# Issuing the next block's K, V and Q projections between the score and value steps of the attention stage

## The chip, the cores and the metric

The kernel runs on all eight cores of one Trainium2 chip. Each core takes half of one of four sequences (2,048 tokens of its own and, for the upper half, the 2,048 tokens before them), and no core talks to another. The metric is the device time of the slowest core in microseconds.

## What is computed

One layer of a decoder trunk. Cut to what matters here:

```python
h = rmsnorm(x) * g
qa, ka, va, za, qg, kg, vg, glr, zg, gate_a, gate_b = split(h @ w_in)
# branch A: three head groups of 8 heads x 64, (window, dilation) = (128,1), (512,4), (2048,16)
q, k = rotary(head_rmsnorm(qa)), rotary(head_rmsnorm(ka))
o, m, l = banded_softmax_attention(q, k, va)    # per group, in each residue class mod the dilation
att = merge of the three groups, weighted by their softmax denominators
y_a = (att * silu(za)) @ w_att_proj
# branch B: chunked gated linear attention
y_b = (gla(qg, kg, vg, glr) * silu(zg)) @ w_gla_proj
x = x + (sigmoid(gate_a) * y_a + sigmoid(gate_b) * y_b) @ w_out
x = x + (p @ w_ple) * sigmoid(rmsnorm(x) * g_ple @ w_ple_gate)
```

## The kernel before, in words

The program is a chain of stages with a barrier between them: normalise and transpose x into `hTo`/`hTh`; the dilated attention (the stage that is changed); the gated linear attention; the gates; the output projection with the per-layer embedding. Only the attention stage matters here. Instructions are written out in program order; each engine runs its own in that order, and `Sched` puts a semaphore wait ahead of an instruction where a tile that it reads or writes was last touched by another engine. So where a call stands in the Python text sets its place in every engine's queue.

The attention stage runs the three head groups one after the other, dilation d = 16, 4 and 1. In each residue class the tokens fall into blocks of 128; the first block of a class is a halo block (it gives keys and values to its successor and has no queries). d = 16 has 16 classes of one halo and one full block, so halo and full blocks alternate; d = 4 has 4 classes of one halo and four full blocks; d = 1 has one halo and 16 full blocks. That makes 69 blocks, 48 of them full.

The loop at L591 is a software pipeline over blocks. Iteration i does, in this order:

- `stageA` for block i (L432): eight matmuls of 512 columns for K (L438), eight for V (L443) and, if it is no halo, eight for Q (L452), into a ring of three PSUM banks. Behind K and behind Q stands `norm_early` (L393): ACT writes the squares (L396) and a copy (L397) to SBUF. Behind V stands the ACT copy of V (L446). In d = 1, two loads on SP's queue fetch the results of the other two groups (L459).
- `stageC` for block i-2 (L498), if that is a full block. `scores2(0)` writes two mask matmuls (L512, L514) and eight 64-row score matmuls (L521, L524) into banks 4 and 5, and ACT takes their exponentials into `PT` (L530). Then, as `mid`, stands `stageB` of block i-1. Then come `pv2(0,0)`, `scores2(1)`, `pv2(0,1)`, `pv2(1,0)` and `pv2(1,1)`; each `pv2` is four matmuls of 65 columns (L538, L540) that need one exponential. At the end, for d = 16 and 4, DVE and ACT copy the sums out (L553, L554) and SP stores them; for d = 1, DVE adds the three groups and divides (L559, L561, L564, L565), PE transposes the result (L571) and DVE copies it to `uaT` (L573).
- `stageB` for block i-1 (L477), inside stageC or, where stageC is left out, right after stageA: PE transposes the normalised K and Q (L487), DVE copies kT out of bank 3 (L495) and ACT copies qT (L493). Both write the key of bank 3, so the second waits for the first.
- `stageA2` for block i (L463): the norm and rotary of K and Q, step by step in turn. DVE reduces the squares (L411), ACT takes Ln and Exp (L413, L415), DVE scales (L416), multiplies by gains (L418), and does the rotary (L424, L426, L428); POOL scales the other 48 columns (L420). Both tiles of each ring of two (`sqs`, `tmpn`) are in use for one full block.
- `pf.pump(2)`: two steps of the next stage's weight load, each a load on SP's queue into one of three staging tiles and an ACT conversion (L245). Each group has 24 steps, so its first 12 iterations have two each.

## Time and profile before

| what | value |
| --- | --- |
| time, median of 3 runs | 1829.97 us (1824.03 to 1912.02) |
| time of the profiled execution | 1831.18 us |
| its span on the slowest core (core 6) | 1829.7 us |
| spans of the eight cores | 1807.3 to 1829.7 us |
| PE, DVE, ACT, POOL busy | 1361.0, 961.6, 848.9, 140.5 us |
| attention stage in that span | from 113 to about 876 us |

The span is the time between the first and the last instruction of the slowest core; 1.5 us of the measured time lie outside it. A row of the timeline gives the start in us, the busy time, engine, line, operation, how many instructions were merged, and in brackets how long the engine had been idle and what ended that. Matmuls are pipelined, so eight that start within 1.73 us show 1.9 us busy. "PEclk" is the granted TensorE clock as a share of 2.4 GHz; 0.50 is 1.2 GHz.

Of the kernel before, what the change touches and what calls it, by code (L numbers as in the profile page):

```python
# [9 lines left out]
AF = mybir.ActivationFunctionType  # L10
# [123 lines left out]
def build_program(debug=False, stop_after=99):  # L134
    nc = bass.Bass("TRN2", target_bir_lowering=False)
    S = Sched(nc)
# [137 lines left out]
    def group_w_steps(loader, gidx, eng):  # L274
# [25 lines left out]
        out=ang, in0=posf.to_broadcast([128, NB, 8]), in1=invt.unsqueeze(1).to_broadcast([128, NB, 8]), op=ALU.mult))  # L300
# [59 lines left out]
    def hsrc(L0, n, step, c):  # L360
        src, s = (hTh, L0) if L0 < T else (hTo, L0 - T)
        return src[:, c, s:s + (n - 1) * step + 1:step]
# [3 lines left out]
    Wsel = {}  # L366
# [26 lines left out]
    def norm_early(ps_key, ps):  # L393
        sk, sqs = sqs_r.next()
        tk, raw = tmpn_r.next()
        S.op("act", [ps_key], [sk], lambda: nc.scalar.activation(out=sqs, in_=ps, func=AF.Square))  # L396
        S.op("act", [ps_key], [tk], lambda: nc.scalar.activation(  # L397
            out=raw.rearrange("p h e -> p (h e)"), in_=ps, func=AF.Copy))
        return (sk, sqs, tk, raw)
# [32 lines left out]
    def stageA(d, blk):  # L432
        r, B, halo, bid = blk
        L0 = r + d * 128 * B
        info = {"blk": blk, "halo": halo}
        kb, kbank = pring.next()
        for c in range(8):
            S.op("pe", [Wsel["key"]], [kb], lambda: nc.tensor.matmul(  # L438
                kbank, lhsT=hsrc(L0, 128, d, c), rhs=Wsel["k"][:, c, :], start=(c == 0), stop=(c == 7)))
        info["kearly"] = norm_early(kb, kbank)  # L440
        vb, vbank = pring.next()
        for c in range(8):
            S.op("pe", [Wsel["key"]], [vb], lambda: nc.tensor.matmul(  # L443
                vbank, lhsT=hsrc(L0, 128, d, c), rhs=Wsel["v"][:, c, :], start=(c == 0), stop=(c == 7)))
        Vk, Vt = V_r.next()
        S.op("act", [vb, "Vinit"], [Vk], lambda: nc.scalar.activation(  # L446
            out=Vt[:, :, 0:64], in_=vbank.rearrange("p (h e) -> p h e", e=64), func=AF.Copy))
        info["V"] = (Vk, Vt)
        if not halo:
            qb, qbank = pring.next()  # L450
            for c in range(8):
                S.op("pe", [Wsel["key"]], [qb], lambda: nc.tensor.matmul(  # L452
                    qbank, lhsT=hsrc(L0, 128, d, c), rhs=Wsel["q"][:, c, :], start=(c == 0), stop=(c == 7)))
            info["qearly"] = norm_early(qb, qbank)
            if d == 1:
                J0 = B - 16
                for dd in (4, 16):
                    nk_, nt_ = nat_r[dd].next()
                    S.dma("sp", nk_, [], [nk_], nt_.rearrange("p b e -> p (b e)"), scr[dd][J0 * 128:(J0 + 1) * 128, :])  # L459
                    info["nat%d" % dd] = (nk_, nt_)  # L460
        return info

    def stageA2(info):  # L463
        bid = info["blk"][3]
# [30 lines left out]
                S.op("dve", [bk], [ok, bk], lambda: nc.vector.tensor_copy(out=o, in_=pvw[:, w]))  # L495
            info["kT" if w == 0 else "qT"] = (ok, o)

    def stageC(d, info, prev, mid=None):  # L498
        r, B, halo, bid = info["blk"]
        Bo = B - 16 // d  # L500
        J = Bo
        kTk, kT = info["kT"]
        qTk, qT = info["qT"]
        Vk, Vt = info["V"]
        pkTk, pkT = prev["kT"]
        pVk, pV = prev["V"]
        msk = mask4h if prev["halo"] else mask4

        def scores2(st):
            xb, xbank = sring[d].next()  # L510
            yb, ybank = sring[d].next()
            S.op("pe", ["const"], [xb], lambda: nc.tensor.matmul(  # L512
                xbank, lhsT=ident, rhs=msk, start=True, stop=False, skip_group_check=True))
            S.op("pe", ["const"], [yb], lambda: nc.tensor.matmul(  # L514
                ybank, lhsT=ident, rhs=msk, start=True, stop=False, skip_group_check=True))
            for pi in range(2):
                hp = 2 * st + pi
                for (kk, ktile, kkey) in ((0, pkT, pkTk), (1, kT, kTk)):
                    reg = slice((2 * pi + kk) * 128, (2 * pi + kk + 1) * 128)
                    last = (pi == 1 and kk == 1)  # L520
                    S.op("pe", [kkey, qTk], [xb], lambda: nc.tensor.matmul(  # L521
                        xbank[:, reg], lhsT=ktile[0:64, hp, :], rhs=qT[0:64, hp, :], start=False, stop=last,
                        skip_group_check=True))
                    S.op("pe", [kkey, qTk], [yb], lambda: nc.tensor.matmul(  # L524
                        ybank[:, reg], lhsT=ktile[64:128, hp, :], rhs=qT[64:128, hp, :], start=False, stop=last,
                        skip_group_check=True))
            res = []
            for (bk_, bank_) in ((xb, xbank), (yb, ybank)):
                Pk, PT = PT_r.next()
                S.op("act", [bk_], [Pk], lambda: nc.scalar.activation(out=PT, in_=bank_, func=AF.Exp, scale=0.125))  # L530
                res.append((Pk, PT))
            return res

        def pv2(st, which, Pk, PT):
            for pi in range(2):
                h = 2 * (2 * st + pi) + which
                reg = PVb[h // 4][:, (h % 4) * 65:(h % 4) * 65 + 65]
                S.op("pe", [Pk, pVk], ["PV%d" % (h // 4)], lambda: nc.tensor.matmul(  # L538
                    reg, lhsT=PT[:, (2 * pi) * 128:(2 * pi + 1) * 128], rhs=pV[:, h, :], start=True, stop=False))
                S.op("pe", [Pk, Vk], ["PV%d" % (h // 4)], lambda: nc.tensor.matmul(  # L540
                    reg, lhsT=PT[:, (2 * pi + 1) * 128:(2 * pi + 2) * 128], rhs=Vt[:, h, :], start=False, stop=True))

        r0 = scores2(0)
        if mid is not None:
            mid()
        pv2(0, 0, *r0[0])
        r1 = scores2(1)
        pv2(0, 1, *r0[1])
        pv2(1, 0, *r1[0])
        pv2(1, 1, *r1[1])  # L550
        if d != 1:
            ok_, ot = ost_r.next()
            S.op("dve", ["PV0"], [ok_], lambda: nc.vector.tensor_copy(out=ot[:, 0, :], in_=PVb[0][:, 0:260]))  # L553
            S.op("act", ["PV1"], [ok_], lambda: nc.scalar.activation(out=ot[:, 1, :], in_=PVb[1][:, 0:260], func=AF.Copy))  # L554
            row0 = (512 * Bo + r) if d == 4 else r
            S.dma("sp", ok_, [ok_], [ok_], scr[d][row0:row0 + 127 * d + 1:d, :], ot.rearrange("p b e -> p (b e)"))
            return
        for hb in range(2):
            S.op("dve", ["PV%d" % hb, info["nat4"][0]], ["pmA"], lambda: nc.vector.tensor_tensor(  # L559
                out=pmA[:, hb, :], in0=PVb[hb][:, 0:260], in1=info["nat4"][1][:, hb, :], op=ALU.add))  # L560
            S.op("dve", ["pmA", info["nat16"][0]], ["pmA"], lambda: nc.vector.tensor_tensor(  # L561
                out=pmA[:, hb, :], in0=pmA[:, hb, :], in1=info["nat16"][1][:, hb, :], op=ALU.add))
        pm4 = pmA.rearrange("p b (h e) -> p (b h) e", e=65)
        S.op("dve", ["pmA"], ["rl"], lambda: nc.vector.reciprocal(out=rl, in_=pm4[:, :, 64]))  # L564
        S.op("dve", ["pmA", "rl"], ["uab"], lambda: nc.vector.tensor_tensor(  # L565
            out=uab, in0=pm4[:, :, 0:64], in1=rl.to_broadcast([128, 8, 64]), op=ALU.mult))
        bk, bank = trbank
        pv = bf_view(bank)[:, 0:512].rearrange("p (c t) -> p c t", t=128)
        flat = uab.rearrange("p h e -> p (h e)")
        for c in range(4):  # L570
            S.op("pe", ["uab", "const"], [bk], lambda: nc.tensor.transpose(  # L571
                out=pv[:, c, :], in_=flat[:, c * 128:(c + 1) * 128], identity=ident))
        S.op("dve", [bk], ["uaT"], lambda: nc.vector.tensor_copy(out=uaT[:, :, J * 128:(J + 1) * 128], in_=pv))  # L573

    for gidx, (d, gi) in enumerate(GROUPS):
# [13 lines left out]
        L = blocks[d]  # L589
        infos = [None] * len(L)  # L590
        for i in range(len(L) + 2):  # L591
            if i < len(L):
                infos[i] = stageA(d, L[i])
            doB = (lambda: stageB(infos[i - 1])) if 0 <= i - 1 < len(L) else None
            if 0 <= i - 2 < len(L) and not infos[i - 2]["halo"]:
                stageC(d, infos[i - 2], infos[i - 3], mid=doB)
            elif doB is not None:
                doB()
            if i < len(L):
                stageA2(infos[i])  # L600
            pf.pump(2)
# [465 lines left out]
```

How the kernel before makes its waits and increments, by code:

```python
    def _need(self, eng, toks):  # L44
        best = {}
        for t in toks:
            if t is None:
                continue
            k, v = t
            if v > best.get(k, 0):
                best[k] = v
        for k, v in best.items():
            if eng == "pe" and k == "E_pe":
                continue
            if self.waited.get((eng, k), 0) >= v:
                continue
            self.E[eng].wait_ge(self.sems[k], v)
            self.waited[(eng, k)] = v
            self.nwait += 1
# [17 lines left out]
    def op(self, eng, reads, writes, fn):  # L77
        self.deps(eng, reads, writes)
        inst = fn()
        k = "E_" + eng
        self.cnt[k] += 1
        inst.then_inc(self.sems[k], 1)
        self.commit((k, self.cnt[k]), reads, writes)
        self.ninst += 1
# [1 line left out]
    def dma(self, q, slot, reads, writes, out, in_):  # L86
        self.deps(q, reads, writes)
        k = "D_" + slot
        self._sem(k)
        inst = self.E[q].dma_start(out=out, in_=in_)
        self.cnt[k] += 16
        inst.then_inc(self.sems[k], 16)
        self.commit((k, self.cnt[k]), reads, writes)
        self.ninst += 1
# [1 line left out]
    def pe_drain(self):  # L96
        v = self.cnt["E_pe"]
        if v > self.waited.get(("pe", "E_pe"), 0):
            self.E["pe"].wait_ge(self.sems["E_pe"], v)
            self.waited[("pe", "E_pe")] = v
            self.nwait += 1
```

### The profile page before, as it was taken

The page shows a single profiled execution, that of the slowest core. Times are in us where ns is not written, and L with a number is a line of the kernel's source. Part 1 is how long each engine was busy: PE and PEld are TensorE (multiplying, and loading weights), DVE is VectorE, ACT ScalarE, POOL GpSimd, SP SyncE. Part 2 cuts the span into 40 slices and gives each one's busy share as a digit, 9 for nine tenths or more (in the row PEclk, how much of TensorE's full clock was granted, in tenths as well). Part 3 has the DMA queues.
Part 4 walks back from the last instruction along what each step waited for, and adds up shares of the span by engine and source line. Part 5 has one row for each costly group of instructions (what it writes and reads, how often), then busy time and mean ns, then how long its engine had stood idle before and what let it go on. Part 6 is the DMA issues. An engine that isn't in the chain of part 4 may idle for free.

```text
span 1829.7 us, 29535 instructions; the slowest of 8 cores (1807.3 to 1829.7 us)
## 1 busy us (share of the span) xinstructions
PE 1361.0 (74%) x9184; PEld 730.8 (40%) x9184; DVE 961.6 (53%) x2187; ACT 848.9 (46%) x1782; POOL 140.5 (8%) x142
## 2 busy tenths in 40 slices
PE   1367788767878777776299998888496999935886
PEld 1234444433434333332155556655242444412332
DVE  3556666656557476676245555555243333334544
ACT  3665545445555455443055555665272121104564
POOL 0011211211112111111000000000000000000000
PEclk9999989988889788887599999999698999977998
DMA  5932200012110121000300000000652000064231
GB/s 148 293 117 57 63 10 7 10 30 44 56 44 13 53 59 42 20 24 7 92 1 1 1 1 1 2 1 1 185 184 92 1 1 1 1 206 150 93 115 59
DMA packets 44412, 104.63 MB, mean 57 GB/s; under 512 B 6720, under 2 KB 15168, under 8 KB 44256
## 3 DMA queue, kind: packets, MB, share of 16 engines
q1 hardware_dynamic: 41952, 94.34, 17.5%
q0 software_dynamic: 2304, 8.39, 1.3%
q8 instruction: 76, 1.25, 0.3%
q14 instruction: 80, 0.66, 0.1%
HBM read 90.06 MB, written 12.65 MB: 56 GB/s over the span
## 4 chain that ended last, share of the span: by engine, by line
PE 55%; issue 12%; DVE 11%; DMA 10%; ACT 10%; DVEq 0%; SPq 0%; ACTq 0%; POOL 0%; POOLq 0%
PE bank L883 6%; PE bank L438 6%; PE bank L879 4%; PE bank L443 4%; DMA sb<-w_in 4%; PE bank L847 4%; PE bank L686 3%; PE bank L712 3%; PE bank L452 3%; PE bank L976 3%; ACT sb L530 3%; DMA sb<-xs 2%; PE bank L930 2%; DVE sb L411 2%; PE bank L663 2%
## 5 line engine op out<-in xcount | busy, mean ns | idle before, releaser
L438 PE MATMUL bank<-sb,sb 128*128 128x512 bf16 x552 | 183.1, 491 | 7.1 <-POOL sb L390 3.1
L420 POOL TENSOR_TENSOR sb<-sb,sb 128x384 bf16<-128x384 f32 x117 | 130.9, 1135 | 613.0 <-PE bank L438 241.1
L443 PE MATMUL bank<-sb,sb 128*128 128x512 bf16 x552 | 142.8, 405 | 0.0
L883 PE MATMUL bank<-sb,sb 128*128 128x512 bf16 x512 | 122.6, 383 | 14.4 <-DVE sb L227 14.4
L712 PE MATMUL bank<-sb,sb 128*128 128x512 bf16 x512 | 118.0, 379 | 20.2 <-ACT sb L657 20.2
L530 ACT ACTIVATE sb<-bank 128x512 bf16<-128x512 f32 x192 | 104.7, 604 | 39.5 <-PE bank L540 22.5
L886 ACT ACTIVATE sb<-bank 128x512 f32<-128x512 f32 x64 | 38.2, 597 | 168.3 <-PE bank L883 163.4
L396 ACT ACTIVATE sb<-bank 128x512 f32<-128x512 f32 x117 | 69.4, 593 | 82.5 <-PE bank L438 35.8
L418 DVE TENSOR_TENSOR sb<-sb,sb 128x128 f32<-128x128 f32 x117 | 105.0, 929 | 2.4 <-DVE sb L418 0.3
L424 DVE TENSOR_TENSOR sb<-sb,sb 128x64 f32<-128x64 f32 x468 | 100.4, 253 | 9.3 <-DVE sb L424 0.6
L438 PEld LDWEIGHTS bank<-sb,sb 128*128 128x128 bf16 x552 | 72.8, 141 | 80.4 <-issue 61.3
L538 PE MATMUL bank<-sb,sb 128*128 128x65 bf16 x384 | 52.1, 202 | 70.8 <-ACT sb L530 69.5
L416 DVE TENSOR_TENSOR sb<-sb,sb 128x512 f32<-128x512 f32 x117 | 76.6, 689 | 52.2 <-ACT sb L415 52.2
L847 PE MATMUL bank<-sb,sb 128*128 128x512 bf16 x384 | 85.8, 385 | 23.2 <-DVE sb L227 20.8
L777 ACT ACTIVATE sb<-sb,sb 128x256 bf16<-128x256 f32 x124 | 63.0, 508 | 83.3 <-DVE sb L775 42.3
L443 PEld LDWEIGHTS bank<-sb,sb 128*128 128x128 bf16 x552 | 71.7, 130 | 69.0 <-issue 28.9
L487 PE MATMUL bank<-sb,sb 128*128 128x128 bf16 x468 | 40.8, 231 | 75.5 <-DVE sb L428 75.2
L879 PE MATMUL bank<-sb,sb 128*128 128x512 bf16 x384 | 93.5, 379 | 2.2 <-DVE sb L851 2.2
L452 PE MATMUL bank<-sb,sb 128*128 128x512 bf16 x384 | 90.7, 379 | 0.0
L340 PE MATMUL bank<-sb,sb 128*128 128x128 bf16 x256 | 32.4, 307 | 77.8 <-DVE sb L332 76.7
L411 DVE TENSOR_REDUCE sb<-sb 128x8 f32<-128x512 f32 x117 | 75.3, 676 | 20.5 <-ACT sb L396 12.7
L245 ACT ACTIVATE sb<-sb,sb 128x512 bf16<-128x512 f32 (+2 forms) x80 | 57.5, 719 | 60.8 <-DMA sb<-w_in 57.5
(138 smaller groups left out, 2531.4 us busy)
## 6 DMA issues: line engine op xcount, KB each, us to landing
sb<-xs SPq DMA_DIRECT2D x48, 512.0 KB, 6.6
sb<-w_in SPq DMA_DIRECT2D x96, 256.0 KB, 3.8
sb<-w_in SPq DMA_DIRECT2D x32, 512.0 KB, 5.1
out<-sb POOLq DMA_DIRECT2D x16, 512.0 KB, 3.2
scr<-sb SPq DMA_DIRECT2D x32, 130.0 KB, 1.9
sb<-scr SPq DMA_DIRECT2D x32, 130.0 KB, 2.2
sb<-w_pb SPq DMA_DIRECT2D x8, 512.0 KB, 4.4
sb<-w_out SPq DMA_DIRECT2D x8, 512.0 KB, 5.1
```

The lines of the kernel that those rows point to most:

```text
L411: lambda: S.op("dve", [sk], [qk_], lambda: nc.vector.tensor_reduce(out=ssq, in_=sqs.rearrange("p (h e) -> p h e", e=64), axis=AX.X, op=ALU ...
L418: lambda: S.op("dve", [tk], [k16], lambda: nc.vector.tensor_tensor(out=t16, in0=raw[:, :, 0:16], in1=gb[:, 0:16].unsqueeze(1).to_broadcast ...
L420: lambda: S.op("pool", [tk], [ok], lambda: nc.gpsimd.tensor_tensor(out=on[:, :, 16:64], in0=raw[:, :, 16:64], in1=gb[:, 16:64].unsqueeze(1 ...
L424: steps.append(lambda i=i, a=a, b=b: S.op("dve", [k16], [rk], lambda: nc.vector.tensor_tensor(out=rt[:, i], in0=a, in1=b, op=ALU.mult)))
L438: S.op("pe", [Wsel["key"]], [kb], lambda: nc.tensor.matmul(kbank, lhsT=hsrc(L0, 128, d, c), rhs=Wsel["k"][:, c, :], start=(c == 0), stop=( ...
L443: S.op("pe", [Wsel["key"]], [vb], lambda: nc.tensor.matmul(vbank, lhsT=hsrc(L0, 128, d, c), rhs=Wsel["v"][:, c, :], start=(c == 0), stop=( ...
L452: S.op("pe", [Wsel["key"]], [qb], lambda: nc.tensor.matmul(qbank, lhsT=hsrc(L0, 128, d, c), rhs=Wsel["q"][:, c, :], start=(c == 0), stop=( ...
L530: S.op("act", [bk_], [Pk], lambda: nc.scalar.activation(out=PT, in_=bank_, func=AF.Exp, scale=0.125))
L712: S.op("pe", [KV], [vb], lambda: nc.tensor.matmul(vbank, lhsT=hs[c], rhs=Wvg[:, c, half * 512:(half + 1) * 512], start=(c == 0), stop=(c = ...
L847: S.op("pe", [wk], [zb], lambda: nc.tensor.matmul(zbank, lhsT=Wz[:, c, fc * 128:(fc + 1) * 128], rhs=hTo[:, c, tok], start=(c == 0), stop= ...
L879: S.op("pe", [wk], [yb], lambda: nc.tensor.matmul(ybank, lhsT=Wp[:, c, cols], rhs=src[:, c, tok], start=(c == 0), stop=(c == nk - 1)))
L883: S.op("pe", [gk2], [gb2], lambda: nc.tensor.matmul(gbank2, lhsT=Wg[:, c, cols], rhs=hTo[:, c, tok], start=(c == 0), stop=(c == 7)))
```

## The change

`stageA` no longer issues its matmuls; it returns three functions that do. `stageC` takes four fillers in place of the one `mid`: K, V and Q of block i and then `stageB` of block i-1, which moves from behind `scores2(0)` to behind `pv2(1,1)`. Where there is no stageC the four run one after the other, which is the order as before. No instruction is added or removed.

```diff
@@ stageA
-        kb, kbank = pring.next()
-        for c in range(8):
-            S.op("pe", [Wsel["key"]], [kb], lambda: nc.tensor.matmul(kbank, ...))
-        info["kearly"] = norm_early(kb, kbank)
+        def part_k():
+            kb, kbank = pring.next()
+            for c in range(8):
+                S.op("pe", [Wsel["key"]], [kb], lambda: nc.tensor.matmul(kbank, ...))
+            info["kearly"] = norm_early(kb, kbank)
...
+        def part_v():
...
+        def part_q():
+            if halo:
+                return
...
-        return info
+        return info, [part_k, part_v, part_q]
@@ stageC
-    def stageC(d, info, prev, mid=None):
+    def stageC(d, info, prev, fill=(None, None, None, None)):
...
         r0 = scores2(0)
-        if mid is not None:
-            mid()
+        run(fill[0])
         pv2(0, 0, *r0[0])
         r1 = scores2(1)
+        run(fill[1])
         pv2(0, 1, *r0[1])
         pv2(1, 0, *r1[0])
+        run(fill[2])
         pv2(1, 1, *r1[1])
+        run(fill[3])
@@ the loop over blocks
-                infos[i] = stageA(d, L[i])
+                infos[i], parts = stageA(d, L[i])
             doB = (lambda: stageB(infos[i - 1])) if 0 <= i - 1 < len(L) else None
             if 0 <= i - 2 < len(L) and not infos[i - 2]["halo"]:
-                stageC(d, infos[i - 2], infos[i - 3], mid=doB)
-            elif doB is not None:
-                doB()
+                stageC(d, infos[i - 2], infos[i - 3], fill=(parts[0], parts[1], parts[2], doB))
+            else:
+                for f in (parts[0], parts[1], parts[2], doB):
+                    if f is not None:
+                        f()
```

## Rows read from the trace of the kernel before

**Rows 1.** Busy time by stretch: d = 16, d = 4 in two parts, d = 1.

```profile
core 6: us, PE busy (x) PEld busy (x) DVE busy (x) ACT busy (x) POOL busy (x), PEclk, DMA share, GB/s
113.20:401.70 288.50, 217.08 (x1408) 126.92 (x1409) 181.99 (x480) 149.73 (x344) 53.23 (x48) 0.92 0.11 30
401.70:530.30 128.60, 102.60 (x633) 49.34 (x632) 71.56 (x192) 71.75 (x162) 21.21 (x19) 0.82 0.23 54
530.30:626.90 96.60, 72.72 (x544) 37.26 (x541) 62.61 (x170) 50.46 (x123) 19.16 (x17) 0.89 0.06 19
626.90:876.00 249.10, 180.37 (x1172) 83.89 (x1172) 163.94 (x426) 111.96 (x253) 37.34 (x33) 0.81 0.14 35
```

**Rows 2.** Waits of PE over the span: total us, times, longest.

```profile
PE bank L487 <- DVE sb L428: 75.2, 34, 6.3
...
PE bank L538 <- ACT sb L530: 69.5, 121, 3.7
...
PE bank L571 <- DVE sb L565: 38.8, 16, 2.7
```

**Rows 3.** Timeline of PE, d = 16: one pair of iterations, and K ten pairs on.

```profile
203.58 0.61 PE L487 MATMUL bank<-sb,sb 128*128 128x128 bf16 x8 [2.87 <-DVE sb L428]
204.02 1.90 PE L438 MATMUL bank<-sb,sb 128*128 128x512 bf16 x8
...
207.48 1.89 PE L452 MATMUL bank<-sb,sb 128*128 128x512 bf16 x8
...
211.19 0.19 PE L538 MATMUL bank<-sb,sb 128*128 128x65 bf16 x1 [0.72 <-ACT sb L530]
...
212.32 0.20 PE L538 MATMUL bank<-sb,sb 128*128 128x65 bf16 x1
...
220.38 0.91 PE L487 MATMUL bank<-sb,sb 128*128 128x128 bf16 x7 [2.87 <-DVE sb L428]
...
378.28 1.90 PE L438 MATMUL bank<-sb,sb 128*128 128x512 bf16 x8
```

**Rows 4.** Timeline of DVE in the same pair.

```profile
204.29 0.42 DVE L495 COPY sb<-bank 128x512 bf16<-128x512 bf16 x1 [0.67 <-PE bank L487]
...
212.80 0.43 DVE L553 CAST sb<-bank 128x260 bf16<-128x260 f32 x1 [1.80 <-PE bank L540]
213.14 1.27 DVE L411 TENSOR_REDUCE sb<-sb 128x8 f32<-128x512 f32 x2
```

**Rows 5.** Timeline at the end of d = 16: scores right behind stageB.

```profile
395.75 0.42 DVE L495 COPY sb<-bank 128x512 bf16<-128x512 bf16 x1 [1.07 <-PE bank L487]
...
396.27 0.60 ACT L493 ACTIVATE sb<-bank 128x512 bf16<-128x512 bf16 x1 [6.66 <-DVE sb L495]
397.01 0.26 PE L521 MATMUL bank<-sb,sb 64*128 64x128 bf16 x1 [0.51 <-ACT sb L493]
```

**Rows 6.** Busy time in a stretch of d = 16 at the lower clock.

```profile
220.40:226.40 6.00, 6.00 (x21) 2.85 (x22) 3.54 (x9) 3.38 (x8) 1.05 (x1) 0.50 0.00 0
```

**Rows 7.** Timeline of PE, d = 4: two stageB's, one iteration apart.

```profile
555.50 0.61 PE L487 MATMUL bank<-sb,sb 128*128 128x128 bf16 x8 [0.42 <-DVE sb L428]
...
565.32 0.61 PE L487 MATMUL bank<-sb,sb 128*128 128x128 bf16 x8 [2.14 <-DVE sb L428]
```

**Rows 8.** Timeline of ACT, d = 4: output copy, then the weight conversion.

```profile
492.84 0.39 ACT L554 ACTIVATE sb<-bank 128x260 bf16<-128x260 f32 x1 [0.67 <-PE bank L540]
...
497.47 1.54 ACT L245 ACTIVATE sb<-sb,sb 128x512 bf16<-128x512 f32 x2 [3.75 <-DMA sb<-w_in]
```

**Rows 9.** Timeline of PE and DVE, d = 1: one iteration, and stageB nine on.

```profile
714.35 0.62 PE L487 MATMUL bank<-sb,sb 128*128 128x128 bf16 x8
...
718.50 0.43 DVE L559 TENSOR_TENSOR sb<-bank,sb 128x260 f32<-128x260 f32 x1 [0.39 <-PE bank L540]
...
720.71 0.38 PE L571 MATMUL bank<-sb,sb 128*128 128x128 bf16 x4 [2.40 <-DVE sb L565]
...
721.54 1.27 DVE L411 TENSOR_REDUCE sb<-sb 128x8 f32<-128x512 f32 x2
...
844.70 0.62 PE L487 MATMUL bank<-sb,sb 128*128 128x128 bf16 x8
```

More of the change, by code:

```diff
@@ L435, in stageA @@
         info = {"blk": blk, "halo": halo}
-        kb, kbank = pring.next()
-        for c in range(8):
-            S.op("pe", [Wsel["key"]], [kb], lambda: nc.tensor.matmul(
-                kbank, lhsT=hsrc(L0, 128, d, c), rhs=Wsel["k"][:, c, :], start=(c == 0), stop=(c == 7)))
-        info["kearly"] = norm_early(kb, kbank)
[L441 to L449, printed above, removed]
+        def part_k():
+            kb, kbank = pring.next()
+            for c in range(8):
+                S.op("pe", [Wsel["key"]], [kb], lambda: nc.tensor.matmul(
+                    kbank, lhsT=hsrc(L0, 128, d, c), rhs=Wsel["k"][:, c, :], start=(c == 0), stop=(c == 7)))
+            info["kearly"] = norm_early(kb, kbank)
+        def part_v():
+            vb, vbank = pring.next()
+            for c in range(8):
+                S.op("pe", [Wsel["key"]], [vb], lambda: nc.tensor.matmul(
+                    vbank, lhsT=hsrc(L0, 128, d, c), rhs=Wsel["v"][:, c, :], start=(c == 0), stop=(c == 7)))
+            Vk, Vt = V_r.next()
+            S.op("act", [vb, "Vinit"], [Vk], lambda: nc.scalar.activation(
+                out=Vt[:, :, 0:64], in_=vbank.rearrange("p (h e) -> p h e", e=64), func=AF.Copy))
+            info["V"] = (Vk, Vt)
+        def part_q():
+            if halo:
+                return
             qb, qbank = pring.next()
@@ L541, in pv2, with run @@
                     reg, lhsT=PT[:, (2 * pi + 1) * 128:(2 * pi + 2) * 128], rhs=Vt[:, h, :], start=False, stop=True))
+        def run(f):
+            if f is not None:
+                f()
         r0 = scores2(0)
-        if mid is not None:
-            mid()
+        run(fill[0])
         pv2(0, 0, *r0[0])
         r1 = scores2(1)
+        run(fill[1])
         pv2(0, 1, *r0[1])
         pv2(1, 0, *r1[0])
+        run(fill[2])
         pv2(1, 1, *r1[1])
+        run(fill[3])
         if d != 1:
@@ L591, in build_program @@
         for i in range(len(L) + 2):
+            parts = [None, None, None]
             if i < len(L):
-                infos[i] = stageA(d, L[i])
+                infos[i], parts = stageA(d, L[i])
             doB = (lambda: stageB(infos[i - 1])) if 0 <= i - 1 < len(L) else None
             if 0 <= i - 2 < len(L) and not infos[i - 2]["halo"]:
-                stageC(d, infos[i - 2], infos[i - 3], mid=doB)
-            elif doB is not None:
-                doB()
+                stageC(d, infos[i - 2], infos[i - 3], fill=(parts[0], parts[1], parts[2], doB))
+            else:
+                for f in (parts[0], parts[1], parts[2], doB):
+                    if f is not None:
+                        f()
             if i < len(L):
```

## Prediction, made before the changed kernel was run

> **What bounds the kernel now.** I read the busy time by stretch first, then the waits of PE, then the timeline of one iteration in each group, engine by engine. In no stretch of the attention stage is an engine full: PE is busy 217 of 288 us in d = 16, 175 of 225 in d = 4 and 180 of 249 in d = 1, DVE 182, 134 and 164 [rows 1]. So the stage is bound by a loop from engine to engine, and the question is what stands in that loop. The waits name three candidates [rows 2]: 75.2 us in which stageB's transposes wait for the end of the norm on DVE, 69.5 us in which a value step waits for an exponential, and 38.8 us in which d = 1's transposes wait for the merge. The change aims at the second sort, 121 waits of 0.6 us on average.
>
> In d = 16 the loop closes over a pair of iterations. StageB starts at 203.58, when the norm of a full block is done; K, V and Q follow from 204.02, 1.73 us each since Q starts at 207.48; then scores, value steps with their waits, and the sums' copy at 212.80, which on DVE's queue stands ahead of the next norm; that norm starts at 213.14 and ends at 220.38, where the next stageB starts [rows 3, 4]. That is 16.80 us, of which the norm is 7.24; the average over ten pairs, K to K from 204.02 to 378.28, is 17.43. The value step's wait lies in this loop, but so does all that the change puts between scores and that copy.
>
> **What changes.** No instruction is added or taken out, so PE, DVE, ACT and POOL do the same work. What is moved are 24 matmuls (16 for a halo), five ACT passes, the eight transposes with two evictions, and in d = 1 two SP loads; those are fetched two iterations ahead and stand before the same weight loads on SP as now, so I cost them at nothing, and late by a whole iteration they would still be in time. POOL's order doesn't change. Three things get a new place:
>
> *StageB ahead of the next scores.* Today K, V and Q, 5.2 us, hide the evictions of kT and qT. Now the first score matmul waits for them with only two masks in between. The kernel has this order once, at the end of d = 16: L495 starts, 0.52 later L493, 0.74 later the first score, which waited for it [rows 5]. With 0.71 from stageB's start to L495 (203.58 to 204.29) the wait ends 1.97 us after stageB's start [rows 3, 4].
>
> *StageB's kT copy ahead of the sums' copy on DVE.* DVE runs in order, so the next norm now starts only after K, V, Q and stageB.
>
> *ACT's exponentials right behind the Ln and Exp of the norm and the weight conversion.* Today they stand behind stageA.
>
> **d = 16.** The new loop from one full stageB to the next: 1.97 to the first score, some 0.4 for the scores (an estimate: 1.13 for a value step with a score step, 211.19 to 212.32, less 0.12 for the value step and the two masks), K 1.73, value step and scores 1.13, V 1.73, two value steps 0.24, Q 1.73, one value step 0.12, 0.5 to the halo's kT copy (four transposes in place of eight), 0.35 for that copy, 0.34 from the sums' copy to the norm (212.80 to 213.14), norm 7.24: 17.48 us [rows 3, 4]. The exponentials are hidden by K and V, so the wait of 0.72 in this loop goes; K, V and Q were in series with the norm before too. New in the loop are 1.5 us of eviction (1.97 less the 0.44 from stageB to K at 204.02) and the halo's stageB with its copy, which stood beside an exponential before. So the undisturbed pair grows from 16.80 to 17.48.
>
> The clock comes on top. PE's gap ahead of stageB grows from 2.87 to about 4.7 us (17.48 less 12.7, where V of the halo ends). After a 2.87 us gap the old kernel sometimes kept the full clock (K in 1.90 us busy at 204.02 [rows 3]) and sometimes ran the next 6.0 us all at 0.50, 1.2 GHz [rows 6]. At full clock those 6 us would be 3, so the price of a pair lies between 0 and 3.0. I take 1.0: the gap is longer, but the first 2 us of the slow stretch now fall on the eviction wait, which doesn't get longer by much. So 18.5 against the average of 17.43, times 15 pairs: +16 us (bounds +1 to +46). The first six pairs also have conversions in front of an exponential, 1.5 us of which K hides most: +2.
>
> The Trainium skill ("TensorE: Matmul & The Clock Gate", section on HAM oscillation in real kernels) says that a wait in every turn of a loop makes each turn start at the lower clock, and advises to keep the matmuls together instead of spreading them between waits. The 6.0 us above agree, the 1.90 us do not always; by that rule every pair would pay, which is the slower rival below.
>
> **d = 4.** Today one iteration is 9.82 us, stageB to stageB [rows 7]. Here the new order helps DVE: from stageB 0.71 to kT, 0.35 to the sums' copy, 0.34, norm 7.24, so 8.64; PE needs 1.97 + 0.4 + 1.73 + 1.13 + 1.73 + 0.24 + 1.73 + 0.12 = 9.05, with some 0.1 for an exponential. In the second stretch, without weight loads, eight iterations (three bound by DVE, five by PE) and some 18 us of drain give 90 against 96.6; I take -5, with something for the clock (-7 to 0).
>
> In the first stretch every iteration has two conversions. Their loads stand on SP behind the store of the sums, and ACT waits for them: from L554 at 492.84 to the end of the conversions at 499.0, some 6.1 us [rows 8]. Today K, V and Q cover that. Now L554 comes 1.8 us after stageB's start, ACT is free at 7.9, and 0.74 later (as from L493 to a score [rows 5]) comes the value step that would have been ready at 4.1: PE stands 4.6 us, and the iteration takes 8.65 + 1.13 + 1.73 + 0.24 + 1.73 + 0.12 = 13.6, a halo's 11.9. Six iterations have both a store before and scores behind (four full, two halo): 78. Three more are 29, and the first three, which have no scores, some 20 as now. That makes 127 against 128.6 [rows 1]; with 1.2 us of lower clock behind each of the six gaps I take +6 (-2 to +18). If the covers worked fully, these six would be 9.1 each and 25 us would be gained.
>
> **d = 1.** Today 14.48 us an iteration (714.35 to 844.70 over nine [rows 9]). Now the merge starts behind stageB's kT copy: 0.71 + 0.35, two more adds of about 0.53, then 2.21 from the last L559's start to L571 (718.50 to 720.71), 0.83 to the norm, 7.24: 12.4 on DVE. On PE: L571 at 4.3, 0.2 + 0.4 + 0.4 to K, K to 7.1, exponential (behind Ln and Exp, which end some 2 us after the norm's start at 5.2) at 7.9, then 4.95: 12.9. L571's gap grows from 2.40 to about 3.7, and the lower clock behind it makes scores and K dearer by 2.0, of which the exponential's wait hides 0.8; I take 13.6, and 14.4 in the ten iterations behind a conversion. So 10 x -0.1 and 4 x -0.9, and a drain that is 4 us shorter: -8 (-26 to +5).
>
> **Sum.** +16 + 2 + 6 - 5 - 8 = +11 on the profiled execution's 1831.2 us (span 1829.7 and 1.5 around it; the median is 1.2 lower): 1842 us. Two per cent, about what a measurement tells from no change, is 37 us, so this is no change.
>
> **Rivals.**
>
> *The gaps are filled as meant.* All 69.5 us of exponential waits go and nothing takes their place: 1762 us. For it: PE has the work at hand in each of these gaps. Against: in d = 4 DVE alone needs 8.64 of today's 9.82 us, and in d = 16 the eviction wait takes the place of the exponential's.
>
> *The clock stays up.* With fewer short gaps PE keeps 2.4 GHz: d = 16 +1 and +2, d = 4 -1 and -7, d = 1 14 x (12.9 - 14.5) - 4 = -26: 1800 us. For it: a gap of 2.87 us left the clock alone at 204.02. Against: the remaining gaps are longer.
>
> *The clock falls in every pair of d = 16.* Its place is scores, K and V behind the 4.7 us gap, its price up to 3.0 us a pair and no gain in d = 1 (0 for -8): 15 x 3.05 + 2 + 6 - 5 = +49, 1880 us. It decides, past 2%, from about 2.2 us a pair. For it: the 6.0 us at 0.50. Against: the eviction wait takes part of the slow stretch.
>
> *It doesn't do what it says.* If ACT's order made each filled value step late all the same, the time would be today's 1831; this is inside the forecast.
>
> **How the numbers follow.** Forecast with no change 0.48, gaps filled 0.15, clock up 0.17, clock down 0.20. The range from 1788 to 1886 leaves out the first rival and the far ends. Of the clock-up case a little falls past 2%: faster 0.16, same 0.64, slower 0.20.
>
> **What would show it.** The waits of L538 for L530 fall to a third, with long ones left in d = 4's first half; new waits of L521 for L493 appear, about 1 us, some 45 times; L487's wait for L428 stays long in d = 16 (4 to 5 us a pair) and nearly goes in d = 4 and 1; d = 16 lasts longer than 288 us, d = 1 less than 249. The forecast is wrong if d = 16's pair stays under 17 us, or if d = 4's first stretch falls under 115.

## The result, and the profile after

The changed kernel takes 1876.34 us (median of 10 runs) against 1829.87 for the kernel before in the same comparison: ratio 1.0248, 95% interval 1.0227 to 1.027. It is slower by 46.5 us. Some runs of either kernel are several per cent longer at a lower clock; the ratio leaves them out, and without them the medians are 1873.9 and 1829.2 us, 45 apart. The forecast was 1842, so the sign is right and the size is not: the mechanism of the third rival (the clock falls in every pair of d = 16, 1880 us) came true. That its sum comes so near is in part luck, since it left out a gain of 11 us in d = 1 and put 9 us too little on d = 4's first half.

The profiled execution's span went from 1829.7 to 1871.0 us. Where the 41.3 us are is seen in the busy time by stretch, the same four stretches as in [rows 1]: d = 16, the first twelve blocks of d = 4, its other eight with the drain, and d = 1.

```profile
core 2: us, PE busy (x) PEld busy (x) DVE busy (x) ACT busy (x) POOL busy (x), PEclk, DMA share, GB/s
117.00:450.70 333.70, 242.42 (x1380) 136.15 (x1408) 180.45 (x480) 154.52 (x344) 52.83 (x48) 0.76 0.09 26
450.70:587.50 136.80, 98.19 (x619) 47.76 (x630) 69.56 (x188) 73.18 (x161) 21.11 (x19) 0.85 0.19 51
587.50:681.20 93.70, 71.40 (x535) 37.98 (x542) 63.32 (x172) 53.13 (x125) 19.16 (x17) 0.85 0.06 20
681.20:918.50 237.30, 162.99 (x1150) 78.40 (x1172) 162.49 (x425) 112.14 (x253) 37.35 (x33) 0.84 0.14 37
```

DVE, ACT and POOL are as busy as before, within 5 us a stretch; the stretches differ by what lies between. d = 16 grew by 45.2 us (288.5 to 333.7) and its mean granted clock fell from 0.92 to 0.76. d = 1 shrank by 11.8. The rows compare different cores, and the core of [rows 1] was slow in d = 4's first part; the medians over the eight cores, from first K to first K, are:

| stretch, us | before | after | difference |
| --- | --- | --- | --- |
| d = 16 | 286.1 | 333.0 | +46.9 |
| d = 4, first twelve blocks | 122.2 | 136.9 | +14.7 |
| d = 4, the rest | 96.1 | 93.6 | -2.5 |
| d = 1 | 248.7 | 237.4 | -11.3 |
| a pair of d = 16 (mean of ten) | 17.23 | 20.50 | +3.27 |

The waits of PE answer to [rows 2]. The exponential's wait fell from 69.5 us in 121 cases to 21.0 in 16, which is what the change was to do. Three more waits of a value step, 11.6 us, stand under DVE's L426; they lie in d = 4 and are of the same kind as the long ones that are left. The wait for the norm grew from 75.2 to 93.7, of which 76.5 lie in d = 16. The wait of a first score for qT is new (22.7), and the merge's wait grew from 38.8 to 61.4.

```profile
PE bank L494 <- DVE sb L428: 93.7, 25, 7.8
...
PE bank L583 <- DVE sb L577: 61.4, 16, 4.2
...
PE bank L528 <- ACT sb L500: 22.7, 32, 0.9
...
PE bank L545 <- ACT sb L537: 21.0, 16, 5.2
...
PE bank L545 <- DVE sb L426: 11.6, 3, 3.9
```

One pair of d = 16 on PE's timeline shows where the 3 us went; it answers to [rows 3]. L440, L447 and L459 are K, V and Q, L494 is stageB, L545 a value step. The line numbers are those of the changed kernel.

```profile
218.12 1.01 PE L494 MATMUL bank<-sb,sb 128*128 128x128 bf16 x8 [4.39 <-DVE sb L428]
...
221.21 3.63 PE L440 MATMUL bank<-sb,sb 128*128 128x512 bf16 x8
224.63 0.26 PE L545 MATMUL bank<-sb,sb 128*128 128x65 bf16 x1
...
226.39 2.05 PE L447 MATMUL bank<-sb,sb 128*128 128x512 bf16 x8
...
228.52 1.93 PE L459 MATMUL bank<-sb,sb 128*128 128x512 bf16 x7
...
230.40 0.39 PE L494 MATMUL bank<-sb,sb 128*128 128x128 bf16 x4
230.63 1.90 PE L440 MATMUL bank<-sb,sb 128*128 128x512 bf16 x8
232.36 1.89 PE L447 MATMUL bank<-sb,sb 128*128 128x512 bf16 x8
238.64 1.01 PE L494 MATMUL bank<-sb,sb 128*128 128x128 bf16 x8 [4.39 <-DVE sb L428]
```

After the gap of 4.39 us eight transposes are busy for 1.01 us instead of 0.61 and K for 3.63 instead of 1.90; V at 226.39 (2.05) and Q are nearly or wholly at full speed again. The reader should compare K at 221.21 with K at 230.63, the same form nine microseconds later. The stretches of this pair (gap; stageB to the second scores; V to the halo's V) have these clocks, in the last column but two; the two rows behind them are its slow and its fast part as a whole:

```profile
213.30:218.10 4.80, 0.43 (x2) 0.02 (x1) 4.80 (x16) 2.48 (x5) 2.25 (x2) 0.83 0.73 194
218.10:226.40 8.30, 7.55 (x40) 3.46 (x41) 4.03 (x11) 4.83 (x10) 1.05 (x1) 0.50 0.04 15
226.40:233.80 7.40, 7.35 (x48) 5.05 (x48) 2.40 (x5) 3.88 (x10) 0.00 (x0) 0.98 0.07 20
...
216.50:226.70 10.20, 7.85 (x40) 3.66 (x42) 5.63 (x20) 6.58 (x14) 1.05 (x1) 0.50 0.11 27
226.70:236.90 10.20, 7.50 (x47) 4.87 (x46) 5.50 (x11) 4.37 (x11) 2.25 (x2) 1.00 0.24 64
```

From stageB to the second scores PE runs at 0.50, 1.2 GHz, for all of 8.3 us. The slow part begins 1.6 us before stageB and lasts 10.2 us, half of the pair, and the mean of 0.76 over all of d = 16 says that this recurs. DVE's queue at the end of a pair is as the prediction had it: the halo's kT copy, the sums' copy and the norm stand back to back, behind 6.19 us in which DVE was idle; in [rows 4] no kT copy stood ahead of the sums' copy.

```profile
230.90 0.42 DVE L502 COPY sb<-bank 128x512 bf16<-128x512 bf16 x1 [6.19 <-PE bank L494]
231.24 0.42 DVE L565 CAST sb<-bank 128x260 bf16<-128x260 f32 x1
231.57 1.27 DVE L411 TENSOR_REDUCE sb<-sb 128x8 f32<-128x512 f32 x2
```

### The profile page after: what moved, and what is told of

It reads as the page before. It is cut to its first block, busy times and chain, and to the rows that moved or that the text cites. A ratio compares the mean times of both kernels' runs of the same rounds, so it can differ in the third digit from the quotient of the medians.

```text
span 1871.0 us, 29344 instructions; the slowest of 8 cores (1853.5 to 1871.0 us)
## 1 busy us (share of the span) xinstructions
PE 1356.2 (72%) x9041; PEld 730.3 (39%) x9184; DVE 957.9 (51%) x2187; ACT 858.3 (46%) x1782; POOL 140.0 (7%) x142
## 4 chain that ended last, share of the span: by engine, by line
PE 56%; DVE 13%; issue 12%; DMA 10%; ACT 9%; DVEq 0%; SPq 0%; ACTq 0%; POOL 0%; POOLq 0%
PE bank L898 6%; PE bank L440 6%; PE bank L447 5%; PE bank L894 4%; PE bank L459 4%; DMA sb<-w_in 4%; PE bank L862 4%; PE bank L701 3%; PE bank L991 3%; PE bank L727 3%; DMA sb<-xs 2%; PE bank L528 2%; PE bank L945 2%; DVE sb L411 2%; PE bank L678 2%
## 5 line engine op out<-in xcount | busy, mean ns | idle before, releaser
L440 PE MATMUL bank<-sb,sb 128*128 128x512 bf16 x532 | 176.7, 487 | 9.6 <-POOL sb L390 3.5
L447 PE MATMUL bank<-sb,sb 128*128 128x512 bf16 x536 | 138.1, 402 | 2.7 <-issue 2.4
L502 DVE COPY sb<-bank 128x512 bf16<-128x512 bf16 x69 | 29.3, 425 | 207.9 <-PE bank L494 207.9
L898 PE MATMUL bank<-sb,sb 128*128 128x512 bf16 x503 | 122.2, 384 | 15.4 <-DVE sb L227 15.0
L727 PE MATMUL bank<-sb,sb 128*128 128x512 bf16 x480 | 110.9, 379 | 23.5 <-ACT sb L672 21.8
L396 ACT ACTIVATE sb<-bank 128x512 f32<-128x512 f32 x117 | 69.6, 595 | 118.5 <-PE bank L547 85.7
L537 ACT ACTIVATE sb<-bank 128x512 bf16<-128x512 f32 x192 | 103.5, 591 | 28.3 <-PE bank L531 22.6
L494 PE MATMUL bank<-sb,sb 128*128 128x128 bf16 x468 | 45.0, 247 | 93.7 <-DVE sb L428 93.7
L862 PE MATMUL bank<-sb,sb 128*128 128x512 bf16 x376 | 85.4, 384 | 25.0 <-DVE sb L227 21.3
L440 PEld LDWEIGHTS bank<-sb,sb 128*128 128x128 bf16 x552 | 69.6, 137 | 85.3 <-issue 63.0
L894 PE MATMUL bank<-sb,sb 128*128 128x512 bf16 x375 | 93.1, 382 | 2.8 <-DVE sb L866 2.3
L340 PE MATMUL bank<-sb,sb 128*128 128x128 bf16 x256 | 32.4, 306 | 81.7 <-DVE sb L332 80.6
L459 PE MATMUL bank<-sb,sb 128*128 128x512 bf16 x369 | 90.5, 380 | 0.8
L447 PEld LDWEIGHTS bank<-sb,sb 128*128 128x128 bf16 x552 | 66.2, 127 | 57.1 <-issue 16.8
L898 PEld LDWEIGHTS bank<-sb,sb 128*128 128x128 bf16 x512 | 50.5, 99 | 77.2 <-issue 18.2
```

The lines of the kernel that those rows point to most:

```text
L440: S.op("pe", [Wsel["key"]], [kb], lambda: nc.tensor.matmul(kbank, lhsT=hsrc(L0, 128, d, c), rhs=Wsel["k"][:, c, :], start=(c == 0), stop=( ...
L447: S.op("pe", [Wsel["key"]], [vb], lambda: nc.tensor.matmul(vbank, lhsT=hsrc(L0, 128, d, c), rhs=Wsel["v"][:, c, :], start=(c == 0), stop=( ...
L459: S.op("pe", [Wsel["key"]], [qb], lambda: nc.tensor.matmul(qbank, lhsT=hsrc(L0, 128, d, c), rhs=Wsel["q"][:, c, :], start=(c == 0), stop=( ...
L727: S.op("pe", [KV], [vb], lambda: nc.tensor.matmul(vbank, lhsT=hs[c], rhs=Wvg[:, c, half * 512:(half + 1) * 512], start=(c == 0), stop=(c = ...
L862: S.op("pe", [wk], [zb], lambda: nc.tensor.matmul(zbank, lhsT=Wz[:, c, fc * 128:(fc + 1) * 128], rhs=hTo[:, c, tok], start=(c == 0), stop= ...
L894: S.op("pe", [wk], [yb], lambda: nc.tensor.matmul(ybank, lhsT=Wp[:, c, cols], rhs=src[:, c, tok], start=(c == 0), stop=(c == nk - 1)))
```

## The experiments

The theory after the result: d = 16's loss is mostly the lower clock behind the longer gap, a smaller part the order itself; d = 4's first half loses because ACT waits for weight loads ahead of the exponentials. The rival: the order alone (evictions, halo copy, queues) makes the loop longer and the clock is a by-product. Times of all runs are compared with the kernel before, which took 1825 to 1826 us in these sets.

**The gap filled.** 14 mask matmuls into the bank that the next K overwrites anyway, between a halo's V and stageB.

```diff
+    def keep_busy(n):
+        j = pring.i % 3
+        for _ in range(n):
+            S.op("pe", ["const"], ["pb%d" % j], lambda: nc.tensor.matmul(
+                banks[j], lhsT=ident, rhs=mask4, start=True, stop=True, skip_group_check=True))
@@ the loop, where there is no stageC, ahead of doB
+                if d == 16 and 0 < i < len(L):
+                    keep_busy(14)
```

> The changed kernel with 14 extra mask matmuls of 512 columns in d = 16, between a halo's V and the transposes that wait for the norm, into the PSUM bank that the next K overwrites; the result is the same. Theory (the clock): in the changed kernel PE idles 4.4 us there in every pair and the clock is 0.50 for 10.24 of each 20.48 us; with the gap filled it stays up, a pair takes about 17.5 us, d = 16 falls from 333.7 to some 290 us and the kernel from 1876 to about 1831 us. Rival (the order itself: evictions, halo copy and queues in series with the norm): the pair stays near 20.4 us whatever the clock does, 1870 us or more; with 3 us of matmuls at the lower clock it could even grow.

Measured: 1838.15 us, ratio 1.0068 (1.0048 to 1.0088), so of the loss of 2.5% all but 0.7% came back by adding work. In d = 16 it is 36 us of the 47 (333.0 to 297.4, medians of the cores). The row has the clock at 0.96 in place of 0.76, with more PE work in it:

```profile
118.20:416.00 297.80, 251.66 (x1631) 145.49 (x1632) 180.62 (x480) 153.07 (x344) 53.08 (x48) 0.96 0.10 29
```

The timeline of a pair shows the filler (L590) and a rest of the gap of 1.38 us; stageB and K behind it are at full speed, and K to K is 203.81 - 186.14 = 17.67 us. Later in the group, where no weight conversions are left, pairs of 17.3 and 17.7 us take turns (275.05 - 257.76 = 17.29).

```profile
186.14 1.90 PE L440 MATMUL bank<-sb,sb 128*128 128x512 bf16 x8
187.87 1.89 PE L447 MATMUL bank<-sb,sb 128*128 128x512 bf16 x8
189.60 3.19 PE L590 MATMUL bank<-sb 128*128 128x512 bf16 x14
194.16 0.61 PE L494 MATMUL bank<-sb,sb 128*128 128x128 bf16 x8 [1.38 <-DVE sb L428]
...
196.54 1.95 PE L440 MATMUL bank<-sb,sb 128*128 128x512 bf16 x8
...
203.81 1.90 PE L440 MATMUL bank<-sb,sb 128*128 128x512 bf16 x8
...
257.76 1.90 PE L440 MATMUL bank<-sb,sb 128*128 128x512 bf16 x8
...
275.05 1.90 PE L440 MATMUL bank<-sb,sb 128*128 128x512 bf16 x8
```

The theory expected 290 us for d = 16 and 1831 in all. The mean pair is 17.85 us (median of the cores) and not 17.5, as one pair in three to five still loses the clock and takes 18.6 to 19.4. Against the 16.80 of an undisturbed pair before, the 17.3 to 17.7 are the order's own share, some 0.7 us a pair.

**The gap half filled.** The same with `keep_busy(6)`.

> As the run with the filled gap, but with 6 extra matmuls (1.3 us) in place of 14, so that some 3.1 us of d = 16's gap stay, little more than the 2.87 of the kernel before. Theory (the length of the gap brings the clock down): the clock falls in some pairs only, the pair lies between the 17.85 us of the filled gap and the 20.50 of the open one, at about 18.5, and the kernel near 1848. Rival (any gap in this place, or the matmul pattern around it, brings the clock down in every pair): the pair stays at 20.5 and the kernel at 1875.

Measured: 1864.94 us, ratio 1.0199 (1.018 to 1.0218). The mean pair is 19.57 us (median of the cores), between the open gap's 20.50 and the filled gap's 17.85, but nearer to the open one than expected. PE's wait ahead of stageB is 3.1 or 3.5 us in turn (55.8 us in 16 cases, of which one at the end of the group is 7.9), where the open gap has 4.4 or 4.7. Nearly every pair still pays, in whole or in part, where the theory had only some. A shorter gap costs less, but this run also gives PE more work, and it can't tell the one from the other; that the length of this gap alone decides is not shown, and the kernel before with its gap filled, below, speaks against it.

**Old order in d = 16 alone.**

```diff
+        if d == 16:
+            for f in fill[0:3]:
+                run(f)
         r0 = scores2(0)
-        run(fill[0])
+        run(fill[3] if d == 16 else fill[0])
...
```

> The changed kernel, but d = 16 in the order of before (K, V, Q, scores, stageB, values); d = 4 and d = 1 in the new order. Theory: the whole loss lies in d = 16 (+45 us) and d = 1 gains some 12, d = 4 loses some 5: about 1823 us against 1830 before. Rival (the new order also costs the later groups, and d = 1's gain is a core's scatter): 1830 us or more.

Measured: 1829.67 us, ratio 1.0009 (0.9981 to 1.0037). All of the loss is d = 16's; the theory's 1823 is missed, since d = 4 and d = 1 together give nothing. The rows of d = 16 and of d = 4's first half say why: 284.1 us as before, but 137.4 as after.

```profile
116.40:400.50 284.10, 206.55 (x1407) 125.87 (x1408) 182.15 (x480) 149.68 (x344) 53.23 (x48) 0.96 0.11 30
400.50:537.90 137.40, 101.81 (x631) 48.79 (x630) 69.57 (x188) 73.38 (x161) 21.12 (x19) 0.83 0.18 51
```

**Each half of the change alone.** First stageB behind the last value step, with K, V and Q ahead of the scores (fillers 0 to 2 run ahead of `scores2(0)`):

> One half of the change: stageB behind the last value step, but K, V and Q ahead of the scores as before. Theory: in d = 16 moving stageB puts the halo's copy behind all value steps, so the loop grows to about 18.2 us and PE's gap to some 4 us; the clock falls in each pair and the pair goes to about 20.5 us: 1830 + 45, and with d = 4 unchanged and d = 1 up to 1 us an iteration longer some 1880 us. Rival (the loss comes from the interleaved projections and the eviction wait): d = 16 stays near 288 us and the kernel near 1830 us.

Measured: 1919.83 us, ratio 1.0508 (1.0472 to 1.0544). d = 16 takes 336.0 us, as the theory had it, so moving stageB alone costs as much there. But it isn't the same loss: the clock is 0.86 and not 0.76, so more of it lies in the longer loop and less in the clock than in the change, and the theory's number came right in part by luck. d = 1 takes 280.6, at a clock of 0.74, where I had 15 us over 249, and d = 4, expected unchanged, is 9 and 7 us longer in its two parts (medians of the cores: 131.2 and 103.1):

```profile
116.30:452.30 336.00, 237.52 (x1407) 130.35 (x1408) 180.43 (x480) 153.82 (x344) 52.94 (x48) 0.86 0.08 26
...
686.60:967.20 280.60, 184.67 (x1172) 87.30 (x1172) 162.83 (x426) 113.62 (x253) 37.38 (x33) 0.74 0.11 31
```

In d = 1, K, V and part of Q stand right behind the merge's gap of 4.05 us, and K is busy for 3.62 us. Then the projections alone, with stageB back behind the first scores (`run(fill[3])` ahead of `run(fill[0])`):

> The other half: K, V and Q between the scores and values as in the change, stageB back behind the first scores. Theory: stageB, which waits for the norm, then stands ahead of K, V and Q of the next block on PE, so norm, projections and the next norm are in series: d = 4 some 14.5 us an iteration for 9.8, d = 1 some 17.5 for 14.5, d = 16 about as the change: about 1960 us. Rival (stageB's place is not what matters, the fillers are): within 20 us of the changed kernel's 1876.

Measured in one run: 2053.88 us. The direction is the theory's, the size is not (1960): d = 16, expected about as in the change, takes 374.6 us, d = 1 324.8 at a clock of 0.69, d = 4's second half 133.5. The series of norm, projections and norm lengthens the gap ahead of stageB to 6.47 us, and K behind it runs at half speed once more:

```profile
826.07 1.01 PE L494 MATMUL bank<-sb,sb 128*128 128x128 bf16 x8 [6.47 <-DVE sb L428]
826.88 3.62 PE L440 MATMUL bank<-sb,sb 128*128 128x512 bf16 x8
```

Neither half is good alone, and together they are better than each. The likely reason is read from the order and was not tested by itself: in the change K, V and Q stand ahead of stageB and run while the norm that stageB waits for is still at work.

**The kernel before with its gap filled** (`keep_busy(9)` ahead of `doB()` in d = 16).

> The kernel before with 9 extra mask matmuls of 512 columns (1.95 us at the full clock) in d = 16's gap of 2.87 us ahead of stageB, into the bank that the next K overwrites; the result is the same. Theory (the clock's price also sits in the kernel before, in some pairs): the average pair falls from 17.1 to 17.4 us to the undisturbed 16.80, d = 16 from some 286 to 280 us, the kernel by 4 to 9 us to about 1819. Rival (before, the slow stretches fall on work with slack and cost nothing): within 2 us of before.

Measured: 1820.40 us, ratio 0.9978 (0.9954 to 1.0001). The interval touches 1, so a gain of up to 8 us is likely but not shown; the mean pair is 17.04 us for 17.23 and not the theory's 16.80. The reason is that filling the gap did not keep the clock up: d = 16 has 0.92, as in [rows 1].

```profile
118.50:403.60 285.10, 244.62 (x1522) 141.42 (x1552) 182.18 (x480) 149.50 (x344) 53.31 (x48) 0.92 0.11 30
...
355.88 3.27 PE L438 MATMUL bank<-sb,sb 128*128 128x512 bf16 x8
...
363.11 1.90 PE L438 MATMUL bank<-sb,sb 128*128 128x512 bf16 x8
```

In six to eight of the last ten pairs the halo's K is now the slow one (3.27 us at 355.88) and the full block's K is not (363.11), although PE waits nowhere in these pairs for more than 0.95 us. Such a pair takes 16.9 to 17.2 us: the halo's K has slack, for stageB behind it waits for the norm. So this run says little on what a kept clock would be worth; it shows that the price of the lower clock depends on which matmuls it falls on.

**The store on another queue.** In d = 4's first half the weight loads stand on SP's queue behind the store of the sums. On ACT's timeline the conversion L245 waits 3.46 us for its load, and only behind it come the exponentials (L537); this answers to [rows 8], where K's squares (L396) came behind the conversion, at 498.92.

```profile
516.39 1.53 ACT L245 ACTIVATE sb<-sb,sb 128x512 bf16<-128x512 f32 x2 [3.46 <-DMA sb<-w_in]
517.83 1.06 ACT L537 ACTIVATE sb<-bank 128x512 bf16<-128x512 f32 x2
```

PE stands 4.11 us at the value step that needs that exponential. There are six such stalls in this half, as the prediction had it, of 4.1 us on average (it had 4.6):

```profile
518.66 0.21 PE L545 MATMUL bank<-sb,sb 128*128 128x65 bf16 x1 [4.11 <-ACT sb L537]
```

```diff
-            S.dma("sp", ok_, [ok_], [ok_], scr[d][...], ot.rearrange("p b e -> p (b e)"))
+            S.dma("pool", ok_, [ok_], [ok_], scr[d][...], ot.rearrange("p b e -> p (b e)"))
```

> The changed kernel with the store of the sums (d = 16 and 4) on POOL's DMA queue, so that the weight loads on SP's queue no longer stand behind it. Theory (in d = 4's first twelve iterations ACT waits in its queue for these loads ahead of the exponentials): the stretch from d = 4's first K to its thirteenth falls from 137 us to 110 to 118, and the kernel from 1876 to some 1853. Rival (it is ACT's own work, conversions and norm in front of the exponentials, or the lower clock, and not the loads): the stretch stays above 130 us.

Measured: 1843.41 us, ratio 1.009 (1.006 to 1.0121): some 30 us less than the change, more than the 23 expected. d = 4's first half falls from 136.8 to 106.4 us, below the 122.2 of the kernel before, and its clock rises from 0.85 to 0.95. The waits of L245 for its loads fall from 42.3 us in 21 cases to 4.8 in 4 over the span, so it is these waits that are gone.

```profile
453.30:559.70 106.40, 87.87 (x631) 45.12 (x630) 69.62 (x188) 72.79 (x161) 25.79 (x27) 0.95 0.22 63
```

**d = 1's gap filled** (`keep_busy(14)` ahead of the merge's transposes).

> The changed kernel with 14 extra mask matmuls of 512 columns in d = 1, in the gap of 3.8 us ahead of the merge's transposes. Theory (the lower clock behind this gap is what keeps d = 1's iteration at 14.06 instead of the 12.4 to 12.9 of the sums): the iteration falls to about 13, d = 1 from 237.4 to some 222 us, the kernel to about 1861. Rival (d = 1 waits for exponentials and DVE, the slow stretch is hidden): d = 1 stays above 234 us.

Measured: 1869.82 us, ratio 1.023 (1.0202 to 1.0258); d = 1 falls by only 3.6 us (median of the cores 237.4 to 233.8), which is a miss near the rival's bound. The timeline shows that the theory holds where there are no conversions: stageB to stageB is 861.23 - 848.44 = 12.79 us, in the sums' range of 12.4 to 12.9.

```profile
848.44 0.61 PE L500 MATMUL bank<-sb,sb 128*128 128x128 bf16 x8
849.10 2.97 PE L435 MATMUL bank<-sb 128*128 128x512 bf16 x13
852.94 0.38 PE L590 MATMUL bank<-sb,sb 128*128 128x128 bf16 x4 [0.87 <-DVE sb L583]
...
856.27 0.19 PE L551 MATMUL bank<-sb,sb 128*128 128x65 bf16 x1 [0.35 <-ACT sb L543]
...
861.23 0.61 PE L500 MATMUL bank<-sb,sb 128*128 128x128 bf16 x8
```

With the gap open these iterations take 13.6 us. But most of those with two conversions stay at 14.2 us with the gap filled or open, though d = 1's clock is up at 0.96. My expectation had forgotten what the prediction had counted (14.4 for these); that ACT's conversions ahead of the exponentials are the reason is shown only by the last run below, where they take 13.2 us.

**Conversions on POOL** (`eng="pool"` for the attention stage's weight steps, nothing else).

> The changed kernel with nothing else than the weight conversions of the attention stage on POOL in place of ACT. Theory: ACT no longer waits for the loads, so d = 4's first stretch falls from 137 to 105 or less without moving the store, and d = 1 from 237 to some 228 us; d = 16 keeps its 333: the kernel falls from 1876 to about 1835. Rival (a POOL conversion, in order ahead of the next norm's part on POOL, makes the norm late): 1860 or more.

Measured: 1842.37 us, ratio 1.0083 (1.0068 to 1.0099). d = 4's first half falls to 108.8 us and d = 1 to 234.0 (medians of the cores), so ACT's queue was the place, in d = 4 by the loads' wait and not by the store as such. The 1835 are missed by 7 us, 6 of them in d = 1 (234 for 228), whose gap is open here. The move isn't free: a conversion takes 1.59 us on POOL for 0.72 on ACT, and DVE, with the same 480 instructions in d = 16, is busy for 188.4 us instead of 180.5.

```profile
119.40:452.80 333.40, 244.16 (x1408) 134.57 (x1409) 188.36 (x480) 138.91 (x320) 90.83 (x72) 0.78 0.09 26
```

**Put together.** First: old order in d = 16 with its gap filled, new order in d = 4 and d = 1, store on POOL's queue, d = 1's gap filled.

> Old order in d = 16 with its gap filled (9 matmuls), new order in d = 4 and d = 1, store on POOL's queue, gap of d = 1 filled (14 matmuls). If the three theories hold and add up: 1830 - 6 - 20 - 14 = about 1790 us against 1825 to 1830 before. If only the clock matters, about 1808; if neither the loads nor d = 1's gap are what they seem, no less than 1820.

Measured: 1790.62 us, ratio 0.9796 (0.977 to 0.9822). The 1790 expected were hit by luck: against the run with the old order in d = 16, d = 4's first half gave 33 us where some 20 were counted, d = 1 gave 3 for 14 and d = 16 2 for 6 (medians of the cores). Then with the store back on SP and the conversions on POOL:

> Old order in d = 16 with its gap filled (9 matmuls), new order in d = 4 and d = 1 with d = 1's gap filled (14), the store back on SP's queue, and the weight conversions of the attention stage on POOL in place of ACT. Theory (what is left in d = 4's first half and in ten iterations of d = 1 is the conversions ahead of the exponentials in ACT's queue, 14.4 against the 12.8 us of an iteration without them): d = 1 falls from 236 to some 222 us, d = 4's first stretch stays at or under 105, the kernel falls from 1790.6 to 1770 to 1778. Rival (PE and DVE set these iterations too, or a conversion on POOL holds up POOL's part of the norm): 1788 or more.

Measured: 1782.56 us, ratio 0.9752 (0.9738 to 0.9766), between the theory's 1778 and the rival's 1788. This beats both kernels, the one before by 44 us. d = 1 falls from 236.9 in the run before this one to 228.0 us and an iteration with conversions from 14.2 to 13.2, which shows that the conversions did hold its exponentials up, though the theory had 222; d = 4's first half is 110.6 in this row and 103.8 as a median of the cores.

```profile
401.90:512.50 110.60, 91.80 (x619) 46.92 (x630) 76.89 (x188) 58.90 (x138) 56.48 (x41) 0.88 0.23 63
...
607.00:835.00 228.00, 195.43 (x1369) 92.70 (x1396) 168.43 (x426) 97.48 (x229) 65.99 (x57) 0.96 0.15 39
```

## Why the prediction was right and wrong

**d = 16, the undisturbed loop: right.** 17.48 us were summed; with the gap filled a pair at full clock takes 17.67, or 17.3 and 17.7 in turn where no conversions are left, 17.5 on average. All parts were there: the eviction wait, the halo's copies ahead of the norm, the exponential's wait gone.

**d = 16, the clock: this step failed, by its size.** The prediction put the price of a pair between 0 and 3.0 us and took 1.0, "the gap is longer, but the first 2 us of the slow stretch now fall on the eviction wait". Measured are 20.50 - 17.5 = 3.0 us a pair: the bounds held, but the price is the upper one. The reason given for the low value was wrong in two ways. First, the slow part is not 6.0 us but 10.2, 8.3 of them from stageB on, so the eviction wait takes only its start. Second, the transposes are slow as well, so that wait itself begins later. Read from the rows of the pair above against the terms of the sum: stageB to K takes 3.09 us for 2.37, K 3.42 for 1.73, value step and second scores 1.76 for 1.13, which is 3.0 us in all. With 3.0 in place of 1.0 the sum is 11 + 15 x 2.0 = +41. The filled gap shows the cause: it gives 36 us of d = 16 back and changes nothing but what PE does in that gap. Why the slow part is so long here, and shorter in the kernel before, no run tells.

The Trainium skill's rule ("TensorE: Matmul & The Clock Gate", section on HAM oscillation in real kernels), that a DMA wait in every turn of a loop starts every turn at the lower clock, describes this run, though the wait here is for the norm: every pair paid, at 0.50 for half of its 20.5 us. Its advice, to do the work in one piece ahead of the wait, was not put to the test: with K, V and Q in one piece behind the gap d = 16 took 336.0 us as well, but the wait stood in every pair as before.

**d = 4, first half: mechanism right, size low.** +6 was forecast, +14.7 measured (medians of the cores). The six stalls of PE were 4.1 us on average for 4.6. What was mis-sized is the kernel before, whose first half takes 122.2 us on the median core and not the 128.6 of the one that was read; against 128.6 the profiled core's row grew by 8.2. That ACT's wait for the loads is the cause is shown by the store on POOL's queue and by the conversions on POOL, which give 30 and 28 us back.

**d = 4, second half, and d = 1: right.** -5 and -8 were forecast, -2.5 and -11.3 measured. The iteration of d = 1 without conversion at the full clock was put at 12.9 and is 12.79; with the lower clock it was put at 13.6, and 14.4 behind a conversion, and takes 13.6 and 14.2.

**The first rival** (all exponential waits go and nothing takes their place) fell as argued: 48.5 us of these waits went, and the norm's, the merge's and qT's waits grew by 63.8 in their place (18.5, 22.6 and 22.7).

Of the signs named, the long waits for the norm in d = 16 and d = 1 under 249 us came as said; L538's wait fell to a third by the profile's count and to about half with the waits that stand under DVE; the new qT wait has 32 cases of 0.7 us and not 45 of 1.

## What to carry to other kernels

A loop that runs through several engines is not made shorter by filling the gaps of one of them; what counts is what stands between the end of the slowest chain and its next start, on every queue. If a reorder lengthens one remaining gap of TensorE, look at which matmuls come right behind it: if they are on the loop's path, the lower clock is paid there in every turn, and here a few idle matmuls in the gap were cheaper than the gap. An engine that runs in order carries the waits of its side jobs too: a weight conversion that waits for a load belongs on an engine whose next instruction nobody needs soon, even where it takes longer there.

## What was not expected of the hardware

The length of the one long gap did not tell what the clock would cost. In the kernel before, with gaps of 2.87 us, it was paid in some pairs of d = 16 (mean pair 17.23 us, median of the cores), with 3.1 to 3.5 us in nearly all of them (19.57) and with 4.4 to 4.7 us in all (20.50). But with the gap of the kernel before filled, no wait of PE over 0.95 us was left and the clock fell all the same in six to eight of ten pairs, at 0.1 to 0.4 us each, because it fell on a halo's K that has slack. What brings it down there is open.

In the changed kernel a pair has 10.2 us at 0.50 and as much at 1.00, and its 20.5 us are the two together. Whether the loop fell into step with the clock or set its pace, no run shows.

With the weight conversions on POOL the same instructions of DVE were busy for 8 us more in d = 16 (188.4 for 180.5). The sum is shown, what slows them is not.
